# VectorE's order of the banded attention's steps and the dense steps woven with them

**Profile.** How to read it: one execution, slowest core, us unless ns; L and a number is a source line. 1 busy time by engine, 2 the same in 40 slices (tenths; PEclk the granted TensorE clock), 3 DMA queues, 4 the chain that set the end, 5 groups by cost and what they waited for, 6 DMA issues and landing times.

```text
span 2699.2 us, 37912 instructions
## 1 busy us (share of the span) xinstructions
PE 2302.2 (85%) x16606; PEld 1676.6 (62%) x16606; DVE 1255.6 (47%) x1778; ACT 932.8 (35%) x1528; POOL 54.8 (2%) x40
## 2 busy tenths in 40 slices
PE   8999999556566556666699999999999999998998
PEld 8897785112122111212378888888888888887887
DVE  6567663001000000101287865577656556866655
ACT  6556551000000000000255654455443543743443
POOL 0000000000000000000100000000000000003000
PEclk9999999888878887878899999999999999999999
DMA  7543479999999999999934365665554654313652
GB/s 249 172 156 110 140 281 389 430 432 431 431 430 431 430 431 430 432 431 432 347 110 157 105 224 187 203 234 201 190 187 172 203 184 145 120 60 127 203 187 93
DMA packets 236549, 695.45 MB, mean 258 GB/s; under 512 B 10304, under 2 KB 189888, under 8 KB 221408
## 3 DMA queue, kind: packets, MB, share of 16 engines
q1 hardware_dynamic: 234080, 679.15, 65.9%
q0 software_dynamic: 2016, 13.67, 1.4%
q10 hardware_dynamic: 288, 0.22, 0.0%
HBM read 691.96 MB, written 1.05 MB: 257 GB/s over the span
## 4 chain that ended last, share of the span: by engine, by line
PE 63%; DMA 28%; DVE 6%; ACT 2%; issue 1%; SPq 0%; ACTq 0%; DVEq 0%
DMA af<-in_w_exp_up 18%; PE ps L620 16%; PE ps L622 16%; PE ps L621 16%; DMA af<-in_w_exp_down 9%; PE ps L1765 4%; PE ps L1802 2%; DVE ar L593 2%; PE ps L2771 1%; PE ps L2335 1%; ACT af L1124 1%; DVE af L1163 1%; PE ps L936 1%; PE ps L1232 1%; DVE sm L1202 0%
## 5 line engine op out<-in xcount | busy, mean ns | idle before, releaser
L620 PE MATMUL ps<-ar 128*128 128x512 f32 (+2 forms) x2648 | 926.2, 350 | 7.6 <-DVE ar L3486 2.1
L621 PE MATMUL ps<-ar 128*128 128x512 f32 (+2 forms) x2648 | 906.7, 342 | 0.8 <-issue 0.8
L622 PE MATMUL ps<-ar 128*128 128x512 f32 (+2 forms) x2648 | 907.0, 343 | 0.0
L593 DVE TENSOR_TENSOR ar<-af,ar 128x1024 fp32r<-128x1024 f32 x516 | 609.4, 1229 | 216.4 <-ACT ar L582 216.3
L582 ACT ACTIVATE ar<-af 128x1024 fp32r<-128x1024 f32 x516 | 511.8, 1048 | 130.9 <-PE ps L622 114.2
L620 PEld LDWEIGHTS ps<-ar 128*128 128x128 f32 x2648 | 502.1, 190 | 81.3 <-issue 9.6
L622 PEld LDWEIGHTS ps<-ar 128*128 128x128 f32 x2648 | 502.0, 190 | 59.2
L621 PEld LDWEIGHTS ps<-ar 128*128 128x128 f32 x2648 | 502.7, 190 | 56.4 <-issue 1.5
L1765 PE MATMUL ps<-af 128*32 128x512 f32 x2048 | 322.0, 787 | 230.3 <-DMA af<-in_w_exp_up 153.7
L1765 PEld LDWEIGHTS ps<-af 128*32 128x32 f32 x2048 | 74.9, 139 | 468.6 <-issue 189.3
L1939 DVE TENSOR_TENSOR af<-af,ps 128x512 f32<-128x512 f32 x16 | 11.0, 688 | 534.1 <-ACT af L1849 534.1
(11 more groups left out here) (324 smaller groups left out, 1655.3 us busy)
## 6 DMA issues: line engine op xcount, KB each, us to landing
af<-in_w_exp_gate SPq DMA_DIRECT2D x30, 4096.0 KB, 33.5
af<-in_w_exp_up SPq DMA_DIRECT2D x30, 4096.0 KB, 33.4
af<-in_w_exp_down SPq DMA_DIRECT2D x28, 4096.0 KB, 33.6
af<-in_ffn_w_in SPq DMA_DIRECT2D x88, 1024.0 KB, 5.7
af<-in_ffn_w_out SPq DMA_DIRECT2D x44, 1024.0 KB, 5.2
af<-in_w_in SPq DMA_DIRECT2D x34, 1024.0 KB, 5.3
af<-in_sgu_w_in SPq DMA_DIRECT2D x16, 1024.0 KB, 6.9
af<-in_w_exp_down SPq DMA_DIRECT2D x7, 2048.0 KB, 12.0
```

Source lines behind the costliest of these rows:

```text
L593: e.tensor_tensor(self.WL[load.pair][:, c], self.base(i)[:, c], f_(self.WH[load.pair][:, c]), ALU.subtract).then_inc(*self.dve.inc(("lo", ...
L620: e.matmul(o, lh, rh, start=start, stop=False, skip_group_check=True)
L621: e.matmul(o, lh, rl, start=False, stop=False, skip_group_check=True)
L622: return e.matmul(o, ll, rh, start=False, stop=stop, skip_group_check=True)
```

**Old kernel.**

- median of 3 runs: 2701.94 us (2701.65 to 2703.44)
- profiled execution: 2701.89 us, span 2699.2 us
- busy over the span: PE 2302.2 us (85%), DVE 1255.6 (47%), ACT 932.8 (35%)
- mean granted TensorE clock: 0.938 of full
- chain that ended last: PE 63%, DMA 28%, DVE 6%, ACT 2%
- stage of the change: about 207 to 310 us from the span's start

**Task.**

```python
h = rmsnorm(x, attn_norm_g)
da_q, da_k, da_v, wa_q, wa_k, wa_v, xa_q, gates = jnp.split(h @ w_in, offsets, axis=-1)
...
# window_attention, for each block of 128 queries
sc = jnp.einsum('bqhgd,bkhd->bhgqk', qi, kb).astype(jnp.float32) * scale
sc = jnp.where(valid, sc - slopes * dist.astype(jnp.float32), -jnp.inf)
p = jax.nn.softmax(jnp.concatenate([sc, sinks], axis=-1), axis=-1)[..., :span]
o_wa = jnp.einsum('bhgqk,bkhd->bqhgd', p.astype(vb.dtype), vb)
...
o_da = rmsnorm(o_da, subln_g) * (1.0 - lam_init)
gate = jax.nn.sigmoid(gates.reshape(b, s, N_BRANCH, d))
merged = (gate[:, :, 0] * (o_da @ w_da_o) + gate[:, :, 1] * (o_wa @ w_wa_o)
          + gate[:, :, 2] * (o_xa @ w_xa_o))
x = x + merged @ w_out
# then 16 experts (w_exp_gate, w_exp_up, w_exp_down), and the second and third block
```

**Change tried.** In the stage of the banded attention VectorE takes its dense step ahead of its attention step in each of the 26 turns. `weave` always advances the generator whose share of steps would be smaller, and at a tie the one that was handed over first; with 26 and 26 steps each turn is a tie, so the arguments' order is the order within a turn. No instruction is added or removed, and no other engine's program changes.

```diff
@@ -1608,7 +1608,7 @@
 
         def wa_bias(i):
             return [(self.C("d2"), -float(np.exp2(np.float32(-8.0) * np.float32(h + 1) / np.float32(16)))) for h in HEADS_OF[4][2 * i:2 * i + 2]]
-        weave(self.v_attention(e, "wa", 8, wa_bias, sink=0), dense_b(), 26, 26)
+        weave(dense_b(), self.v_attention(e, "wa", 8, wa_bias, sink=0), 26, 26)
         self.end(dve, "xa_in")
         self.v_split(e, "wa", self.waq, self.op)
 
```

**After the run.**

| | before | after |
|---|---|---|
| median of 4 runs | 2702.08 us (2701.65 to 2703.44) | 2715.15 us (2713.19 to 2715.49) |
| profiled execution, span | 2699.2 us | 2711.5 us |
| mean granted TensorE clock | 0.938 | 0.936 |

A forecast was written before the change was run, and what follows sets the result against it. TensorE is busy almost throughout, so VectorE's delays to it count: 7.5 us in turns 0 to 4, about 1, 0.8, 2.3 and 0.3 in turns 8, 14, 17 and 20, sum 12; predicted 2714 us, range 2708 to 2719.

The forecast's parts named there:

- Turns 0 to 4: Stage start: the lo split delays the first bias, VectorE then waits for ScalarE's copy; transposes 6.4 us late, 7.5 lost.
- late read-outs of PSUM: Behind the first pair's late transposes: late read-outs raise the loss from 6.4 us to 7.5.
- Turn 8: The 2.49 us wait turns round: third pair's transposes now wait for the normalisation; about 1 us lost, not 2.5 won.
- the gain that its dense step might have brought: Rival in turn 8: dense step first wins back the wait it ends, 1.5 to 2.5 us; no chance given.
- Turns 14 and 20: Turn 14: a 2.36 us split ahead of the normalisation exceeds its slack by some 0.8 us; turn 20 adds 0.3.
- Turn 17: Read-out needs TensorE's dense step; normalisation ends 3 us later, turn 18's transposes wait, 0.93 wait goes: about 2.3 us lost.
- The sum: All turns' losses in the banded attention stage: 12 us, perhaps 1 more where the clock falls after a wait.
- The way to the end: Behind the stage: experts' weights enter buffers this block frees, so nearly all the loss reaches the end: 2714 us.
- the later losses only follow from a late start: Follow-up rival: turns 0 and 2 make VectorE late; later turns then cost less than 2 us; no chance given.

**Why the prediction was right.**

In each of the stage's 26 turns VectorE takes one step of the attention (it normalises one pair of heads and adds the bias to the scores of the next) and one of the dense matmuls' side work. The change only moved the dense step ahead of the attention step. The forecast was 2714 us; the kernel took 2715.15 against 2702.08. The main cause is that VectorE's attention step stands at the head of what the other engines wait for, and now starts later by the dense work ahead of it and by what that work waits for. In the trace TensorE's waits in the stage rose from 4.8 to 15.6 us, 11.8 of these at the transposes, which need the normalisation; with 2.0 us more that TensorE's work itself took, most of it at the lower clock, the stage grew by 12.8 us.

- **Turns 0 to 4, forecast 7.5 us:** measured 7.5. The chain was as said: split of 2.36 us ahead of the first bias, exponentials and ScalarE's rounded copy later by 2.3, split and scaling behind that copy, then the normalisation. The transposes were to start 6.4 us late and did by 6.3. With the dense step first in turns 0 and 2 alone the kernel took 2709.31 us (1.0026 of before), and in turn 2 alone 2706.14. The 1.1 us that I added for late read-outs of PSUM was the right size for a wrong reason in that trace, so luck: it was the clock, 0.50 behind the wait of 5.60 us, and TensorE needed 5.39 us and not 3.72 for the transposes and the dense step behind them.
- **Turn 8, forecast 1 us lost:** the exchange of waits was as said, 3.24 us at the transposes for 2.49 at the next ones, 0.8 lost there. What I left out came behind it: the delayed bias delays the exponentials and ScalarE's next rounded copy, and TensorE's dense step two turns on (dense step 10) waited 1.69 us for a PSUM bank. In all the turn cost 2.3. Alone, this turn came to 1.0006 of before (0.9997 to 1.0016), without the gain that its dense step might have brought.
- **Turns 14 and 20, forecast 0.8 and 0.3:** measured 0.7 and 0.3.
- **Turn 17, forecast 2.3 lost:** mis-sized. I let both read-outs follow TensorE's dense step; one of the two was done earlier, and only the second (0.69 us) stood ahead of the normalisation. The transposes waited 2.25 us and not 3, and the turn cost 1.3. With turns 0 and 2 put back, the profile shows the low clock behind the same wait, and the turn cost 2.9.
- **Not forecast:** 0.6 us near the end of the stage, where a dense step waited for ScalarE's read-out behind late exponentials.
- **The sum:** 12 us forecast and 12.8 measured in the stage. That it is so close is in part luck: turn 8 came out 1.3 us dearer, turn 17 1.0 cheaper, and 0.6 was not seen.
- **The way to the end:** the experts' weights, which set the pace behind this block, were to come later by nearly all of the loss, and did: the first was issued 12.5 us later, and the spans differ by 12.3. This agreement is within what executions vary by: with the dense step first in turn 8 alone 4.0 us in the stage came with 0.8 in the span, in turns 0 and 2 alone 7.3 with 9.6.
- **What the sum had not seen:** I read the loss almost wholly as the late normalisation. With the normalisation put back ahead of the dense step, and only the bias left behind it, the kernel still took 2713.28 us, 1.0043 of before (1.0026 to 1.0059). The transposes' waits fell from 11.8 us to 1.1, but 10.3 us of waits for PSUM banks came up: the late bias makes ScalarE's exponentials late, and in ScalarE's order the read-outs and rounded copies that free the banks stand behind them. So the late bias by itself costs nearly as much as the whole change: TensorE's waits rose by 8.5 us, against 10.8, and the low clock cost some 3 us more. Curing the wait that shows won about 2 us of 13 by the medians, which the intervals don't tell from nothing. What the late normalisation costs by itself was not run; only the waits at the transposes speak for it. The Trainium skill, "TensorE: Matmul & The Clock Gate", in "Architectural detail: the array is 16× 32×32, not 1× 128×128", says that "ACT/DVE are strict FIFO"; the traces agree, since VectorE stood idle for 2.90 us in turn 2, until 219.77, for a rounded copy, while the normalisation behind it needed nothing of that copy and its exponentials had ended by 218.72.

That the later losses only follow from a late start is out: with turns 0 and 2 put back and all others left changed, the waits at the transposes were the same 3.24 and 2.24 us and the kernel took 2709.01 us, 1.0022 of before. The two parts together make the whole, within their intervals of about 0.001: 1.0026 and 1.0022 against 1.0048.

What stays open is the share of the clock in each execution: it fell at different places in the profiles, and no run held it at one level.

**What to carry to other kernels.**

Within a woven turn an engine should first take the step that other engines wait for soonest, and a step with a wait of its own (here the split that needs ScalarE's copy) shouldn't stand ahead of one that could already run. Price such an order by following every product of the delayed step, also through the next engine's queue: the wait that the profile names may hide one of nearly the same length. With the 11.8 us at the transposes cut to 1.1, waits of 10.3 us for PSUM banks came up here. A reorder that removes a visible wait (2.49 us here) can put a longer one ahead of it.

**What the runs showed of the hardware.**

The lower of the clock's two levels (0.50 granted, 1.2 GHz) cost more or less by where it fell. TensorE's dense step 10, which started 6.30 us behind the same transposes each time, took 2.90 us to the next scores in the profile of the whole change (1.00 granted), 4.50 with the dense step first in turn 8 alone (0.50 from 250 to 252 us) and 5.39 with all turns but 0 and 2 (0.50). After a wait of 2.24 us in turn 18 the transposes and the dense step behind them took 5.40 us in one profile (all turns but 0 and 2; 0.57 granted from 286 to 290 us), and 3.77 after 2.25 us in another (the whole change; 1.00). Two profiles with nearly the same waits can so differ by some 2 us in one place.
